# Fetching the next stage's weights behind the expert rows: a change to the seam between a sparse expert layer and the mixer after it

## The chip, the cores and the metric

The program runs on one core of one Trainium2 chip. The metric is device time in microseconds from start to end of one execution, as the median over several executions. All arithmetic is float32; large products split each float32 operand into a rounded upper part and the remainder (type fp32r), and multiply upper by upper, lower by upper and upper by lower.

## The reference, cut to what matters

Two transformer blocks over 512 tokens of width 1024, one after the other. At the seam that the change touches:

```
# first block, end
y = hier_moe(h, ...)                  # 32 experts, top 2 of one group: sum over picks of w * expert(h)
x = x + g_f * y
x = rms_norm(x, final_norm_w)
# second block, start
h = rms_norm_2(x, norm_mix_w) * (1.0 + scale) + shift
proj = h @ w_in_2                     # 7200 + 2048 columns: the mixer's input projection
```

## The kernel before, in words

Activations stand with features on the 128 partitions and tokens along the row: x is the tile xT, 8 feature tiles (KD) of 512 tokens; the 512 tokens are 4 token tiles (TT) of 128. Weights come as a stream of units of 512 KB (UNIT), numbered u. Order is written out by hand per engine; engines wait on counted semaphores.

**The experts.** They are worked in 16 pairs, p = 0 to 15. For a pair, TensorE turns 128 gathered token rows (`turn_rows`), multiplies by gate and up weights (`gate_up`, 8 units), turns the activation (`turn_act`) and multiplies by the down weights (`down(p)`, 4 units, in two halves into banks 4 and 5). `unit_done` counts finished units. Results of pairs 0 to 13 are scattered by token into y_dram in memory. Pairs 14 and 15 skip that: ScalarE scales and rounds them (`rows_up(p, half)`, tile y_up), VectorE makes the remainder (y_low), and TensorE picks them into token order, straight into the 8 banks (`to_tokens`, 32 matmuls on token_pick). ScalarE's `act_out(p)` moves the turned activation out of its bank; `down(p)` waits for it.

**The expert rows.** When pairs 0 to 13 are stored and the last down weights have landed, ScalarE issues eight transfers of 512 KB (`rows_back_in(tt)`, two per token tile, tile names hT, hT, late, arena): both picks' rows of each token. For each token tile ScalarE scales (`scaled_rows`), VectorE adds (semaphore y_picked, counted per token tile), and TensorE turns 8 blocks of 128x128 on top of the banks (matmuls with con as the moving side). When a bank n is complete (y_turned), VectorE adds it to xT (x_moe), ScalarE squares (norm_out_square), TensorE sums the squares (8 matmuls with norm_weight), ScalarE makes the reciprocal root (rstd), VectorE scales, ScalarE adds the shift and rounds (`act_shift_split`, tile mix_h_hi), VectorE makes the remainder (h_lo), and TensorE starts the mixer with `project_both` (dt_hi, hi_start). `spend` fills its wait with matmuls that nobody reads (bank<-con 128x512).

**The mixer's weights.** SyncE (SP) issues nearly all weight transfers on one queue, in program order; ScalarE's go on a second queue. The ring holds 6 units. Unit u is rounded by ScalarE (`act_upper` and `first_upper`, tiles hi_start, hi_con, hi_ring) and its remainder made by GpSimd (tile lo_ring). The mixer's first unit is MIX_FIRST = start = 226, the experts' first MOE_FIRST = 34. After the last down transfer, SP runs

```
for u in range(start, start + RING):
    sp.wait_ge(*at_count("unit_done", MOE_FIRST + ups_before(PAIRS - 3) + 2 + u - start + 1))
    sp.dma_start(ring[:, u % RING, :], w_d[u]).then_inc(S(f"landed{u % RING}"), 16)
```

and then waits for x_moe to store xT (x_kept_dram). `act_upper` waits for `landed` of its unit. ScalarE, like every engine here, works strictly in its written order.

Of the kernel before, what the change touches and what calls it, by code (L numbers as in the profile page):

```python
# [17 lines left out]
P = 128  # L18
# [260 lines left out]
def two_block_program(nc, x_d, w_d, mod_w_d, c_d, col_d, con_d, sma_d, lora_d, combine_d, h_d, y_d, x_kept_d, out_d):  # L279
    with ExitStack() as ctx:  # L280
        signals = {}

        def S(name):

            while name in GOES_ON:
                name = GOES_ON[name][0]
            if name not in signals:
                signals[name] = ctx.enter_context(nc.semaphore(name))
            return signals[name]
# [1329 lines left out]
        def first_uppers(act):  # L1619

            act.preload_act_table_set(LN_EXP)
            act.wait_ge(*at_count("unit_done", MIX_FIRST))
            for u in range(MIX_FIRST, MIX_FIRST + 5):
                act_upper(act, u)

        def dve_moe(dve, steps):
# [150 lines left out]
        def pe_sparse(pe, mm, flip, weights):  # L1777
# [87 lines left out]
            for n in (4, 5):  # L1865
                to_tokens(0, n)
                to_tokens(1, n)
            for tt in range(TT):
                pe.wait_ge(*at_count("y_picked", tt + 1))
                for n in range(KD):  # L1870
                    last = mm(bank[n][:, tt * P:tt * P + P], y_pick[tt][:, 0, n * P:n * P + P], ident, False, tt == TT - 1)
                    if tt == TT - 1:
                        last.then_inc(S("y_turned"), 1)

        def act_sparse(act):
            def rows_out(p, par):
# [13 lines left out]
            def act_out(p):  # L1890

                act.wait_ge(*at_count("act_turned", p + 1))
                act.activation(sparse_act, bank[3][:, 0:2 * P], ACT.Copy).then_inc(S("sparse_act"), 1)
# [14 lines left out]
            def rows_up(p, half):  # L1908
                if half == 0:
                    act.wait_ge(*at_count("sparse_down", p + 1))  # L1910
                else:
                    act.wait_ge(*at_count("unit_done", at["moe_units"] + downs_before(p) + 4))
                d = slice(half * 512, half * 512 + 512)
                act.activation(y_up_r[:, p - STORED, d], bank[4 + half][:, :], ACT.Identity, bias=column("zero"),
                               scale=slot_weight[:, p - STORED:p - STORED + 1]).then_inc(S("y_up"), 1)
# [6 lines left out]
            def first_upper(u):  # L1922
                act.wait_ge(*at_count("unit_done", MIX_FIRST - 4 if u < MIX_FIRST + 2 else MIX_FIRST))
                act_upper(act, u)

            def rows_back_in(tt):
                for j in range(2):
                    act.dma_start(y_pick[tt][:, j, :], y_d[j * T + tt * P:j * T + tt * P + P, :]).then_inc(S(f"picked{tt}"), 16)
# [4 lines left out]
                act.wait_ge(*at_count(f"y_stored{par}", 16 * STORED // 2))  # L1933
            act.wait_ge(*at_count(*moe_home(PAIRS - 1, PAIR_UNITS - 1)[1:]))
            rows_back_in(0)
            rows_up(STORED, 1)
            act_out(PAIRS - 1)
            for tt in range(1, TT):
                rows_back_in(tt)
            first_upper(MIX_FIRST)  # L1940
# [2 lines left out]
            rows_up(STORED + 1, 1)  # L1943
            for tt in range(TT):
                scaled_rows(tt)
            for u in range(MIX_FIRST + 2, MIX_FIRST + 5):
                first_upper(u)

        def dve_sparse(dve):
            def product(p, par):  # L1950
# [136 lines left out]
        def pe_mix2(pe, mm, flip, take, project, project_both, norm_added, rotation):  # L2087
# [86 lines left out]
            def dt_rows(k):  # L2174
# [4 lines left out]
                if k == KD - 1:  # L2179
                    last.then_inc(S("dt_done"), 1)  # L2180

            project_both([(("conv_a", 0, 0), ("conv_y", 2 * (TAPS - 1) + 1), 6), (("conv_b", 0, 0), ("conv_gate", 1), None)],
                         h_tiles, "norm_mix2_h", dt_rows, 3)
            out = take(("norm_out", "sum"), ("norm_out_std", 1))
            pe.wait_ge(*at_count("norm_out_added", KD - 1))
            mm(out[:, :], ones, x_square[:, 0, :]).then_inc(S("norm_out_sum"), 1)
# [811 lines left out]
        def act_shift_split(act, name, shift, upper_r):  # L2998

            for k in range(KD):  # L3000
                act.wait_ge(*at_count(name + "_scaled", k + 1))
                act.activation(upper_r[:, k, :], hT[:, k, :], ACT.Identity, bias=mod[:, shift + k:shift + k + 1]).then_inc(S(name + "_hi"), 1)  # L3002
                if k == 0 and name == "norm_mix":
                    for u in range(4, FIRST):
                        act_upper(act, u)

        def dve_lower(dve, name, shift, upper_r, k):

# [8 lines left out]
        def act_upper(act, u):  # L3017

            if u < FIRST:
                act.wait_ge(*at_count(f"landed{u}", 16))  # L3020
                act.activation(first_hi_r[:, u, :], first_w[:, u, :], ACT.Copy).then_inc(S("split_hi"), 1)
                return
            act.wait_ge(*at_count(f"landed{u % RING}", n_landed(u)))
            if MIX_FIRST + 5 <= u < MIX_FIRST + IN_UNITS:
                act.wait_ge(*at_count("unit_done", u - 2))
            elif u > FFN_FIRST:
                act.wait_ge(*at_count("unit_done", u - 2))
            elif u >= MIX_FIRST + IN_UNITS or FIRST + 2 <= u < MIX_FIRST:
                act.wait_ge(*at_count("unit_done", u - 1))
            act.activation(hi_unit(u), ring[:, u % RING, :], ACT.Copy).then_inc(S("split_hi"), 1)  # L3030
# [303 lines left out]
        def _(sp):  # L3334
# [145 lines left out]
            assert start == MOE_FIRST + MOE_UNITS and out_units % RING == 0  # L3480
            assert start % RING == MOE_FIRST % RING
            for u in range(start, start + RING):
                sp.wait_ge(*at_count("unit_done", MOE_FIRST + ups_before(PAIRS - 3) + 2 + u - start + 1))
                sp.dma_start(ring[:, u % RING, :], w_d[u]).then_inc(S(f"landed{u % RING}"), 16)
            for k in range(KD):
                sp.wait_ge(*at_count("x_moe", k + 1))
# [491 lines left out]
```

## Time and profile before

| what | value |
|---|---|
| median of 3 runs | 1769.72 us (1766.23 to 1772.58) |
| the profiled execution's own time | 1765.87 us |
| its span | 1764.1 us |
| TensorE busy | 1667.8 us, 95% |
| VectorE, ScalarE, GpSimd busy | 54%, 35%, 44% |
| mean granted TensorE clock | 0.984 |
| weights and other reads | 286.56 MB |

The profiled execution lies 3.9 us below the median of the three timed runs. The span runs from the first to the last instruction. The experts' stage runs to about 684 us, the seam to about 705 us, the mixer from there. A busy TensorE counts a matmul as busy from issue to its modelled end, so 95% is not 95% of its peak.

### The profile page before, as it was taken

What the parts mean: (1) busy time and instruction counts of PE and PEld (TensorE: products, weight loads), DVE (VectorE), ACT (ScalarE), POOL (GpSimd) and SP (SyncE); (2) the same over time, 40 slices, a digit from 0 to 9 for tenths busy, and PEclk for the clock granted to TensorE, in tenths of its full rate; (3) what the DMA queues carried; (4) which work ended last, traced back from release to release, by engine and by line L of the source; (5) the groups of instructions that cost most, each with busy time, mean ns of one, the idle gap of its engine ahead of it and who ended that gap; (6) DMA issues with size and microseconds to landing.
All of it is one profiled execution on the core that took longest, in us unless ns stands there. A gap on an engine that the chain in (4) does not pass through costs nothing. (4 is left out here: it accounts for less than half of the span.)

```text
span 1764.1 us, 26717 instructions
## 1 busy us (share of the span) xinstructions
PE 1667.8 (95%) x10750; PEld 1258.9 (71%) x10750; DVE 955.1 (54%) x1380; ACT 613.7 (35%) x1074; POOL 774.5 (44%) x389
## 2 busy tenths in 40 slices
PE   6999999998997888999999999899999999999998
PEld 4868678876332334778777776687887688888887
DVE  6796978554110114767888989765568422222112
ACT  4342833633322215434545544745223311111000
POOL 0442266351110112243342333544554488888884
PEclk9999999999998999999999999999999999999999
DMA  8926235456999996222222222113656232333332
GB/s 310 342 100 168 88 106 159 157 225 226 376 422 425 425 416 240 78 84 87 69 84 68 89 63 81 60 60 131 230 214 254 72 97 97 102 99 96 96 107 72
DMA packets 69127, 294.38 MB, mean 167 GB/s; under 512 B 9475, under 2 KB 9475, under 8 KB 56592
## 3 DMA queue, kind: packets, MB, share of 16 engines
q1 hardware_dynamic: 62528, 275.84, 43.9%
q10 hardware_dynamic: 2160, 8.91, 1.3%
q0 software_dynamic: 4320, 7.93, 1.2%
q8 instruction: 89, 1.46, 0.3%
q14 instruction: 30, 0.25, 0.1%
HBM read 286.56 MB, written 18.09 MB: 173 GB/s over the span
## 5 line engine op out<-in xcount | busy, mean ns | idle before, releaser
L3816 POOL TENSOR_TENSOR lo_ring<-ring,hi_ring 128x1024 fp32r<-128x1024 f32 x80 | 207.0, 2589 | 282.9 <-ACT hi_ring L3030 280.8
L3089 PE MATMUL bank<-h_lo,hi_ring 128*128 128x512 f32 x648 | 253.5, 391 | 0.0
L3089 PE MATMUL bank<-arena 64*64 64x64 f32 (+7 forms) x1736 | 196.8, 362 | 32.6 <-DMA arena<-weights_dram 28.3
L3089 PE MATMUL bank<-mix_h_hi,lo_ring 128*128 128x512 f32 x576 | 225.8, 392 | 0.0
L3089 PEld LDWEIGHTS bank<-arena 128*64 128x64 f32 (+2 forms) x1736 | 99.2, 146 | 117.3 <-issue 106.6
L3089 PE MATMUL bank<-mix_h_hi,hi_ring 128*128 128x512 f32 x416 | 165.7, 398 | 7.9 <-DVE lo_ring L2641 3.5
L2621 DVE SCALAR_TENSOR_TENSOR arena<-bank,col,arena 128x511 f32<-128x511 f32 (+14 forms) x240 | 156.5, 723 | 0.0
L3089 PEld LDWEIGHTS bank<-h_lo,hi_ring 128*128 128x128 f32 x648 | 122.5, 189 | 25.9
L3030 ACT ACTIVATE hi_ring<-ring 128x1024 fp32r<-128x1024 f32 x86 | 91.2, 1063 | 142.6 <-PE bank L3089 142.6
L3089 PE MATMUL bank<-ffn_h_hi,lo_ring 128*128 128x512 f32 x352 | 136.9, 389 | 0.0
L3089 PEld LDWEIGHTS bank<-mix_h_hi,lo_ring 128*128 128x128 f32 x576 | 109.0, 189 | 22.2 <-issue 0.5
L2923 DVE TENSOR_TENSOR arena<-arena,bank 128x512 f32<-128x512 f32 x22 | 15.1, 688 | 182.4 <-PE bank L3089 182.4
L3062 POOL TENSOR_TENSOR lo_ring<-ring,hi_ring 128x1024 fp32r<-128x1024 f32 x43 | 109.7, 2552 | 3.4
L3089 PEld LDWEIGHTS bank<-mix_h_hi,hi_ring 128*128 128x128 f32 x416 | 78.8, 189 | 28.1 <-issue 7.3
L2030 POOL DMA_INDIRECT y_dram<-arena,slot_table x14 | 14.1, 1008 | 184.1 <-DVE arena L1963 184.1
L3060 POOL TENSOR_TENSOR hi_ring<-ring,col 128x1024 fp32r<-128x1024 f32 x43 | 81.4, 1894 | 27.1 <-PE bank L3089 27.1
L3816 POOL TENSOR_TENSOR lo_ring<-ring,hi_con 128x1024 fp32r<-128x1024 f32 x16 | 41.3, 2584 | 117.6 <-ACT hi_con L3030 117.6
L3089 PE MATMUL bank<-ffn_h_hi,hi_ring 128*128 128x512 f32 x232 | 90.3, 389 | 0.0
L3661 DVE SCALAR_TENSOR_TENSOR arena<-arena,late 128x1024 f32<-128x1024 f32 x46 | 69.3, 1526 | 27.4 <-DMA arena<-mod_weights_dram 27.3
L2909 ACT ACTIVATE arena<-bank 128x512 f32<-128x512 f32 x22 | 13.2, 598 | 202.0 <-PE bank L3089 202.0
L3036 POOL TENSOR_TENSOR lo_ring<-ring,hi_ring_1a 128x1024 fp32r<-128x1024 f32 x10 | 33.6, 3361 | 110.2 <-ACT hi_ring_1a L3030 110.2
L1952 DVE TENSOR_TENSOR arena<-arena,bank 128x256 f32<-128x256 f32 x16 | 6.7, 421 | 135.1 <-ACT arena L1888 135.1
(492 smaller groups left out, 3929.3 us busy)
## 6 DMA issues: line engine op xcount, KB each, us to landing
ring<-weights_dram SPq DMA_DIRECT2D x200, 512.0 KB, 3.5
arena<-weights_dram SPq DMA_DIRECT2D x61, 1024.0 KB, 24.6
arena<-mod_weights_dram SPq DMA_DIRECT2D x54, 512.0 KB, 4.8
late<-mod_weights_dram SPq DMA_DIRECT2D x42, 512.0 KB, 4.2
ring<-weights_dram SPq DMA_DIRECT2D x15, 1024.0 KB, 27.8
hT<-weights_dram SPq DMA_DIRECT2D x10, 1024.0 KB, 28.9
late<-weights_dram SPq DMA_DIRECT2D x5, 1024.0 KB, 27.1
xT<-x_dram SPq DMA_DIRECT2D x4, 1024.0 KB, 5.8
```

The source lines that it names most:

```text
L1952: dve.tensor_tensor(sparse_prod, sparse_silu, bank[2 + 4 * par][:, 2 * P:4 * P], ALU.mult).then_inc(S("sparse_prod"), 1)
L2030: pool.indirect_dma_start(out=y_d, out_offset=bass.IndirectOffsetOnAxis(ap=slot_table[:, PAIRS + p:PAIRS + p + 1], axis=0), in_=y_rows[:, ...
L2621: dve.scalar_tensor_tensor(conv_y[:, k, back:T], u[:, 0:T - back], w, conv_y[:, k, back:T], ALU.mult, ALU.add).then_inc(S("conv_y"), 1)
L2909: act.activation(ffn_silu[:, n % 2, :], bank[at[("ffn_gate", n)]][:, :], ACT.Silu).then_inc(S("ffn_silu"), 1)
L2923: dve.tensor_tensor(ffn_act[:, n, :], ffn_silu[:, n % 2, :], bank[at[("ffn_up", n)]][:, :], ALU.mult).then_inc(S("ffn_act"), 1)
L3030: act.activation(hi_unit(u), ring[:, u % RING, :], ACT.Copy).then_inc(S("split_hi"), 1)
L3036: pool.tensor_tensor(ring_r[:, u % RING, :], ring[:, u % RING, :], hi_unit(u).bitcast(F32), ALU.subtract).then_inc(S("split"), 1)
L3060: pool.tensor_tensor(hi, w, column("zero").broadcast_to([P, UNIT]), ALU.add).then_inc(S("split_hi"), 1)
L3062: pool.tensor_tensor(ring_r[:, u % RING, :], w, hi.bitcast(F32), ALU.subtract).then_inc(S("split"), 1)
L3089: return pe.matmul(out, lhsT, rhs, start=start, stop=stop, skip_group_check=True)
L3661: dve.scalar_tensor_tensor(w, w, 1.0, silu_c2 if 48 <= i < MOD_OUT else silu_c, ALU.mult, ALU.mult, accum_out=mod[:, mod_column(i):mod_col ...
L3816: pool.tensor_tensor(ring_r[:, u % RING, :], ring[:, u % RING, :], hi_unit(u).bitcast(F32), ALU.subtract).then_inc(S("split"), 1)
```

## The change

Five edits, all at the seam:

1. SP's wait for the first six mixer units. Before, units 0 to 5 waited for 155 to 160 expert units, counted from MOE_FIRST. After, units 0 and 1 wait for 188 (`down(14)` done) and units 2 to 5 for 192 (`down(15)` done).
2. TensorE turns token tiles 2 and 3 together, feature tile by feature tile, after one wait for y_picked of all four tiles. Before, tile 2 was turned behind its own wait and tile 3 behind the next.
3. ScalarE does `act_out(15)` ahead of `rows_up(14, 1)` instead of behind it.
4. ScalarE rounds mixer units 3 and 4 inside `act_shift_split`, behind feature tiles 1 and 3, instead of ahead of the squares.
5. `spend` in front of the mixer does 2 matmuls instead of 3.

The diff (the branch for experts that overflow does not run here):

```diff
-            for u in range(MIX_FIRST, MIX_FIRST + 5):
+            for u in range(MIX_FIRST, MIX_FIRST + 3):
                 act_upper(act, u)
...
-            for tt in range(TT):
+            def picked_rows(n, *tiles):
+
+                for tt in tiles:
+                    last = mm(bank[n][:, tt * P:tt * P + P], y_pick[tt][:, 0, n * P:n * P + P], ident, False, tt == TT - 1)
+                if tt == TT - 1:
+                    last.then_inc(S("y_turned"), 1)
+
+            for tt in range(2):
                 pe.wait_ge(*at_count("y_picked", tt + 1))
                 for n in range(KD):
-                    last = mm(bank[n][:, tt * P:tt * P + P], y_pick[tt][:, 0, n * P:n * P + P], ident, False, tt == TT - 1)
-                    if tt == TT - 1:
-                        last.then_inc(S("y_turned"), 1)
+                    picked_rows(n, tt)
+            pe.wait_ge(*at_count("y_picked", TT))
+            for n in range(KD):
+                picked_rows(n, 2, 3)
...
             rows_back_in(0)
+            act_out(PAIRS - 1)
             rows_up(STORED, 1)
-            act_out(PAIRS - 1)
...
-            for u in range(MIX_FIRST + 2, MIX_FIRST + 5):
-                first_upper(u)
+            first_upper(MIX_FIRST + 2)
...
-                         h_tiles, "norm_mix2_h", dt_rows, 3)
+                         h_tiles, "norm_mix2_h", dt_rows, 2)
...
+                if k in (1, 3) and name == "norm_mix2":
+                    act.wait_ge(*at_count("unit_done", MIX_FIRST))
+                    act_upper(act, MIX_FIRST + 3 + k // 2)
...
-                sp.wait_ge(*at_count("unit_done", MOE_FIRST + ups_before(PAIRS - 3) + 2 + u - start + 1))
+                sp.wait_ge(*at_count("unit_done", MOE_FIRST + downs_before(PAIRS - 2) + 4 if u < start + 2 else start))
```

TensorE's rows at the seam, before: the turns of token tiles 0 and 1 (hT), 2 (late) and 3 (arena), then the sums of squares (norm_weight), then the filling matmuls.

```order
1110 L3089 MATMUL bank<-con,hT 128x128 x16
1111 L3089 MATMUL bank<-con,late 128x128 x8
1112 L3089 MATMUL bank<-con,arena 128x128 x8
1113 L1533 UNCONDITIONAL_BRANCH
1114 L3089 MATMUL bank<-arena,norm_weight 128x512 x8
1115 L3089 MATMUL bank<-con 128x512 x3
```

And the same place in the changed kernel:

```order
1110 L3099 MATMUL bank<-con,hT 128x128 x16
1111 L3099 MATMUL bank<-con,late 128x128
1112 L3099 MATMUL bank<-con,arena 128x128
...
1125 L3099 MATMUL bank<-con,late 128x128
1126 L3099 MATMUL bank<-con,arena 128x128
1127 L1533 UNCONDITIONAL_BRANCH
1128 L3099 MATMUL bank<-arena,norm_weight 128x512 x8
1129 L3099 MATMUL bank<-con 128x512 x2
```

The eight turns of tile 2 now stand between those of tile 3, so behind the wait for tile 3's rows; one filling matmul is gone.

ScalarE's rows before, from the last `rows_up` of pair 14 to the shift (L1914 rows_up, L1893 act_out, L3030 rounding of a unit, L1919 scaled_rows, L3610 squares, L3002 shift):

```order
242 L1914 ACTIVATE y_up<-bank,col,arena 128x512
243 L1893 ACTIVATE arena<-bank 128x256
...
252 L1919 ACTIVATE late<-late,col,arena 128x1024
253 L1919 ACTIVATE arena<-arena,col 128x1024
254 L3030 ACTIVATE hi_con<-ring 128x1024
255 L3030 ACTIVATE hi_ring_51<-ring 128x1024 x2
256 L1595 UNCONDITIONAL_BRANCH
257 L3610 ACTIVATE arena<-xT 128x512 x8
258 L2970 ACTIVATE rstd<-bank,col 128x512
259 L2972 ACTIVATE rstd<-rstd 128x512
260 L3002 ACTIVATE mix_h_hi<-hT,mod 128x512 x8
```

And after (the same lines, moved by 7 to 10):

```order
241 L1901 ACTIVATE arena<-bank 128x256
242 L1922 ACTIVATE y_up<-bank,col,arena 128x512
...
252 L1927 ACTIVATE arena<-arena,col 128x1024
253 L3040 ACTIVATE hi_con<-ring 128x1024
...
255 L3620 ACTIVATE arena<-xT 128x512 x8
...
258 L3009 ACTIVATE mix_h_hi<-hT,mod 128x512 x2
259 L3040 ACTIVATE hi_ring_51<-ring 128x1024
260 L3009 ACTIVATE mix_h_hi<-hT,mod 128x512 x2
261 L3040 ACTIVATE hi_ring_51<-ring 128x1024
262 L3009 ACTIVATE mix_h_hi<-hT,mod 128x512 x4
```

act_out stands ahead of rows_up, and two roundings have moved from ahead of the squares to between the shifts. SP's rows are the same in number and order; only what the six ring transfers wait for differs.

## Rows read from the trace of the kernel before

**Rows 1.** TensorE's rows of the timeline: start us, us, operation, idle before, releaser
```profile
666.54 5.35 PE L3089 MATMUL bank<-arena 128*64 128x512 f32 x16 [3.70 <-DMA arena<-weights_dram]
673.38 3.65 PE L3089 MATMUL bank<-arena 128*64 128x512 f32 x16 [1.12 <-ACT arena L1893]
...
684.37 1.95 PE L3089 MATMUL bank<-con,hT 128*128 128x128 f32 x16
686.50 2.05 PE L3089 MATMUL bank<-con,hT 128*128 128x128 f32 x16 [0.19 <-DVE hT L2001]
689.03 2.05 PE L3089 MATMUL bank<-con,late 128*128 128x128 f32 x16 [0.47 <-DVE late L2001]
691.48 2.05 PE L3089 MATMUL bank<-con,arena 128*128 128x128 f32 x16 [0.40 <-DVE arena L2001]
693.61 7.10 PE L3089 MATMUL bank<-arena,norm_weight 128*128 128x512 f32 x16
700.55 2.75 PE L3089 MATMUL bank<-con 128*128 128x512 f32 x6
704.61 0.42 PE L3089 MATMUL bank<-mix_h_hi,dt_hi 128*32 128x512 f32 x1 [1.31 <-DVE h_lo L3010]
```

**Rows 2.** SP's, ScalarE's and VectorE's rows of the same timeline
```profile
654.59 1.05 SPq L3424 DMA_DIRECT2D arena<-weights_dram  x1
675.67 1.06 ACT L3030 ACTIVATE hi_start<-ring 128x1024 fp32r<-128x1024 f32 x1 [2.55 <-issue]
680.33 1.24 ACT L1919 ACTIVATE hT<-hT,col,arena 128x1024 f32<-128x1024 f32 x1 [1.31 <-DMA hT<-y_dram]
688.87 1.24 ACT L1919 ACTIVATE arena<-arena,col 128x1024 f32<-128x1024 f32 x1 [1.21 <-DMA arena<-y_dram]
690.14 1.28 DVE L2001 SCALAR_TENSOR_TENSOR arena<-arena 128x1024 f32<-128x1024 f32 x1 [1.17 <-ACT arena L1919]
692.01 5.36 DVE L2004 SCALAR_TENSOR_TENSOR xT<-bank,mod,xT 128x512 f32<-128x512 f32 x8 [0.58 <-PE bank L3089]
692.86 5.18 ACT L3610 ACTIVATE arena<-xT 128x512 f32<-128x512 f32 x8
706.58 0.72 ACT L3002 ACTIVATE mix_h_hi<-hT,mod 128x512 fp32r<-128x512 f32 x1 [0.60 <-DVE hT L2991]
```

**Rows 3.** DMA issues of single stretches: KB each, us from issue to landing
```profile
arena<-weights_dram SPq DMA_DIRECT2D x1, 1024.0 KB, 16.5
...
ring<-weights_dram SPq DMA_DIRECT2D x1, 512.0 KB, 24.5
...
arena<-y_dram ACTq DMA_DIRECT2D x1, 512.0 KB, 13.9
```

**Rows 4.** Ring and y_dram by tile: count, ns min/median/max of an issue, first and last start us
```profile
L3484 SPq DMA_DIRECT2D ring<-weights_dram x6: 432/449/2613, 655.7 to 658.2; - x6
...
L1928 ACTq DMA_DIRECT2D hT<-y_dram x4: 327/394/455, 671.2 to 672.7; - x4
...
L1928 ACTq DMA_DIRECT2D arena<-y_dram x2: 498/562/627, 674.4 to 674.9; - x2
```

**Rows 5.** Busy time by stretch: from:to, us, engines, clock, DMA share, GB/s
```profile
661.00:669.00 8.00, 4.30 (x18) 1.53 (x16) 0.42 (x1) 1.94 (x3) 0.00 (x0) 0.89 1.02 418
671.00:672.00 1.00, 1.00 (x7) 0.19 (x3) 0.33 (x1) 0.00 (x0) 0.00 (x0) 1.00 0.43 176
674.00:683.00 9.00, 9.00 (x41) 5.86 (x38) 2.78 (x3) 4.58 (x5) 4.76 (x2) 1.00 1.02 393
685.00:686.00 1.00, 1.00 (x11) 1.00 (x11) 0.83 (x1) 0.13 (x1) 0.00 (x0) 1.00 0.11 45
687.00:688.00 1.00, 1.00 (x11) 1.00 (x11) 0.32 (x1) 0.65 (x1) 0.00 (x0) 1.00 0.06 25
667.22:670.63 3.41, 3.41 (x10) 1.19 (x8) 0.06 (x1) 0.78 (x1) 0.00 (x0) 0.50 0.85 347
704.61:721.00 16.39, 16.39 (x71) 11.52 (x72) 14.30 (x25) 4.35 (x6) 0.00 (x0) 1.00 0.00 1
```

## The prediction

> **What bounds the kernel now.** I first read the busy shares: TensorE at 95% is the engine to follow, so a wait of TensorE moves the end one for one unless something later absorbs it. Then I read TensorE's rows of the timeline through the seam [rows 1]. The reader is to see a chain with little slack. The turn of token tile 3 starts at 691.48, released by VectorE's sum, which ends at 690.14 + 1.28 = 691.42. I call that moment T. The last turn ends at 693.53, the sums of squares start at 693.61 and run 7.10 us without a break, and the first mixer matmul starts at 704.61. Between 704.61 and 721 TensorE is busy all 16.39 us [rows 5], so what T loses, the end loses.
>
> What sets T? Behind it stand ScalarE's scaling (688.87 to 690.11) and, ahead of that, a transfer: `arena<-y_dram` is named as its releaser [rows 2]. The second transfer of tile 3 was issued at 674.95 and took 13.9 us: it landed at 688.8 [rows 3, 4]. So the seam is bound by the landing of the last expert rows, and the change acts on just that.
>
> Now the transfers. The last down weights were issued at 654.59 and took 16.5 us: landed 671.1 [rows 2, 3]. The six mixer units stand behind them in the same queue; the last, issued at 658.2, took 24.5 us: landed 682.7 [rows 3, 4]. A transfer is done when its slowest of 16 DMA engines is. The shares show how unequal they are [rows 5]: full from 661 to 669, 0.43 in 671 to 672, full again from 674 to 683, then 0.11 and 0.06. One engine in 16 is 0.06. At the end a single late engine carries the last rows. After 671.1 this engine moved its share of six mixer units and eight row transfers, 14 in all, in 688.8 - 671.1 = 17.7 us: 1.26 us each. The others had moved most of their mixer share before 671, while nothing else wanted them.
>
> **The change, part by part.**
>
> *SP's wait.* It moves six transfers, 3.15 MB, out of 655 to 671, where 15 of 16 DMA engines work them off early, into the time of the rows. Units 0 and 1 go when `down(14)` ends, 671.9, 0.7 us behind the first row issue at 671.2 [rows 1, 4]. Units 2 to 5 go when `down(15)` ends, 673.38 + 3.65 = 677.0, less 0.4 us for edit 3. What do the rows lose or gain? The late engine gets nothing off its load: before, 14 shares stood between 671.1 and the last landing. After, the last down weights land at 671.1 as before (they stand ahead of the mixer units in the queue either way), and then the same 14 shares follow. It also waits about 1.6 us for the first row to arrive: the rate in 671 to 672 is down to 176 GB/s, and full rate is there by 674 [rows 5]; I take 672.7. All the other engines now have 14 shares too. By the engine: 672.7 + 14 x 1.26 = 690.3. By the total: 14 x 0.524 = 7.34 MB at the 393 GB/s of 674 to 683 [rows 5] is 18.7 us: 691.4. I take 690.8, so the last rows land **2.0 us later**. Only mixer units that finish after the last row wouldn't count. Units 2 to 5 have data from about 678.6. By then 5.9 us have gone, 4.6 shares, of which two are mixer units and 2.6 are rows; 5.4 rows are left. Served in turn, four units and four rows take 8 shares, to 688.9, and the last 1.4 rows follow. The mixer units are through before the last row. Is it in turn? The late engine shows it: it worked on both from 671 on, with mixer units landing until 682.7, and needed 6.1 us more for 5 of its rows at 1.2 each. So three rows went through beside the units, neither queue first.
>
> The Trainium skill (DMA: Bandwidth & Descriptors, Queues, rings and completion order) says that each DMA engine takes packets in turn from the queues that have work for it, and (Issuing engines are not separate DMA queues) that transfers interleave whichever engine issued them. This speaks against the edit, and the late engine's rows agree with it. If instead the earlier issue went first, the landing would be 672.7 + 10 x 1.26 = 685.3; that is the bound below.
>
> With T at 693.4, the PE side is idle: its work through tile 1 ends about 688.5 (before, 684.15 for `to_tokens`, two turns of 2.05 [rows 1]). ScalarE's rounding of units 0 and 1 (675.67 before [rows 2]) will wait about 1 us for landings, which holds `rows_up(15)`; that eats slack that TensorE has.
>
> *Tiles 2 and 3 together.* Before, tile 2 was turned at 689.03 while tile 3's rows were on their way: 2.05 us, free. After, it stands behind T. TensorE's sums of squares, which bound the stretch (7.10 us of its own work against 5.36 on VectorE and 5.18 on ScalarE [rows 1, 2]), start after 16 turns instead of 8. Before: 693.61 - 691.42 = 2.2 us behind T. After: 4 us. **+1.8 us**. If rows came early enough that TensorE never waited for tile 3, this would cost 0; it can't gain, since VectorE's 0.67 us per feature tile is slower than two turns (0.51) and the sums are slower still (0.88).
>
> *The clock.* The wait for all four tiles leaves TensorE idle from 688.5 to 693.4, 4.9 us. Before, its gaps here were 0.2 to 0.5. What does such a gap cost? The stall of 3.70 us ahead of 666.54 was followed by the granted clock at 0.50, the lower level (1.2 GHz), from 667.22 to 670.63 [rows 1, 5]. The same 16 matmuls took 5.35 us there and 3.65 at the higher level [rows 1]: a fall costs 1.7 us. Nothing excludes two in a row (3.4), or one whose low stretch lies partly in the gap (0). I take **+1.7 us**.
>
> *act_out ahead.* Down(15) starts some 0.4 us earlier (its matmuls waited 1.12 us for it [rows 1]). It ends at a TensorE that then waits for rows: 0. *Roundings moved.* ScalarE's square run started at 692.86 right at VectorE's first x_moe, so nothing was held [rows 2]; 0. Between shifts ScalarE idles 0.60 us per feature tile; a rounding of 1.06 us pushes one shift by under 0.5, and TensorE needs about 2.05 us per feature tile there (16.39 us for eight [rows 5]), more than the 1.3 of VectorE: 0, cover gone only over 0.7 us. GpSimd has until 721 for those units. *One filling matmul less.* The gap ahead of 704.61 grows from 1.31 by 2.75/3 = 0.9 to 2.2 us. The start is set by h_lo, so 0; at worst another fall, 1.7.
>
> **Sum:** 2.0 + 1.8 + 1.7 = +5.5 us on 1765.9, so 1771.4 on the scale of the profiled run. The median of the timed runs is 3.9 us above that run, within their scatter of 6 us. I take 1768.5, nearer the median, as the level of before: the forecast is 1774. The rivals' times go by the same level.
>
> **Rivals.**
>
> *Rows go first, no loss.* If rows landed by 685.3 to 688, T would be at 688.5, TensorE's own limit. The sums would start at 688.4 + 4 and end 693.61 - 692.4 = 1.2 us earlier than before: about -1.3 us, 1767.2. For it: the rows are issued before units 2 to 5. Against: the in-turn reading above, and the shares. Deciding point: the last row landing before the last mixer unit. This also bounds what the seam edits can gain.
>
> *Two falls, or a fall at the fill as well.* 2.6 (landing at 691.4) + 1.8 + 3.4 + 1.7 = +9.5, 1778. For it: idle of 4.9 us is longer than any gap near the seam, and the fill is shorter. Against: the gap of 1.31 cost nothing.
>
> *Faster.* The 3.70 us stall ahead of down(14) [rows 1] waits for weights that land while DMA engines are full (418 GB/s, share 1.02, 661 to 669 [rows 5]), and most of that traffic is mixer units. If taking these away let the late engine's last expert weights through sooner, the stall and its fall would go: -3.7 - 1.7 = -5.4, less the costs at the seam if rows also start that much earlier: about -4 to -7, the sum of the stall and the -1.3 of the rival above at the far end; 1763. It decides if down(14) starts before 664.5. Against: the last expert weights stand ahead in the queue, and the late engine's pace is about 1.2 us per row alone (688.8 back to 682.7) and 1.26 in company, so it isn't slowed by the others.
>
> *The delay doesn't bite:* the rows land within 0.5 us of before and no fall follows: +1.8 to +2.3, 1770.5.
>
> **Chances.** Over 0.3% (5.3 us) is about what a measurement of this kernel can tell from no change. The forecast mechanism (+3.7 to +7.2) 0.50, split about half over and half under the bound. Two falls 0.15, slower. Delay doesn't bite 0.15, same. Rows first 0.10, same. Faster 0.10, of which 0.08 over the bound. Slower 0.40, same 0.52, faster 0.08. Range: the likeliest case's own is 1770 to 1778; to hold 8 in 10 it takes in the rivals down to 1767 and up to 1779.
>
> **What the profile after would show.** Right: last y_dram landing at 690 to 691.5; near-equal DMA engines, so shares stay near 1 to the end; a gap of about 5 us ahead of the turns of late and arena; 32 records of turns, 4 us, behind T; a granted clock of 0.50 within them or the sums; ring transfers landing in 6 to 11 us. Wrong: y_dram landing before 688.8 (sharing isn't in turn, or the late engine wasn't late by load), the stall ahead of 666.54 gone, or TensorE idle under 2 us ahead of T.

## The result, and the profile after

The change made the kernel slower. Seven executions of each kernel, on one chip: before 1768.78 us (1766.23 to 1772.58), after 1778.36 us (one disturbed execution took 9441 us; the other six lie from 1772.31 to 1779.74, and the ratio goes by them). The ratio is 1.0050, with a 95% interval of 1.0033 to 1.0067: +8.8 us, between +5.8 and +11.9. The forecast was 1774, within 1767 to 1779. Of my chances, no change by more than 0.3% held 0.52 and slower 0.40; it is slower. The profiled execution of after took 1774.97 us, with a span of 1773.3 against 1764.1, a mean granted clock of 0.981 against 0.984, and TensorE busy for 1671.8 us, 94%.

Two profiled executions differ by a few us in the experts' stage, whatever the kernel: the first row transfer is issued anywhere from 671.2 to 681.2 us in the traces shown here. So I compare one stretch, cut so that this scatter is outside: from the issue of the first row transfer to SP's next ring transfer behind the six, which goes when the mixer's first unit is used up. Before it is 671.2 to 720.9, 49.7 us. After it is 671.75 to 729.65, 57.9 us: +8.2 of the span's 9.2. Of the rest, 0.55 us is the later issue of the first row and 0.4 the tail behind the stretch.

TensorE after, in the same columns as [rows 1]:

```profile
667.08 5.35 PE L3099 MATMUL bank<-arena 128*64 128x512 f32 x16 [3.71 <-DMA arena<-weights_dram]
673.47 3.65 PE L3099 MATMUL bank<-arena 128*64 128x512 f32 x16 [0.67 <-ACT arena L1901]
...
681.83 0.50 PE L3099 MATMUL bank<-token_pick,y_up 128*128 128x512 f32 x1 [1.75 <-DVE y_low L1987]
...
687.14 3.73 PE L3099 MATMUL bank<-con,hT 128*128 128x128 f32 x32
695.58 0.78 PE L3099 MATMUL bank<-con,late 128*128 128x128 f32 x2 [4.71 <-DVE arena L2008]
...
700.88 7.03 PE L3099 MATMUL bank<-arena,norm_weight 128*128 128x512 f32 x16
707.75 1.89 PE L3099 MATMUL bank<-con 128*128 128x512 f32 x4
711.81 0.42 PE L3099 MATMUL bank<-mix_h_hi,dt_hi 128*32 128x512 f32 x1 [2.17 <-DVE h_lo L3020]
```

The stall ahead of down(14) is unchanged, 3.71 us against 3.70 in [rows 1]. At the turns TensorE now waits 4.71 us, where it waited 0.40. The sums start at 700.88 instead of 693.61 and the mixer at 711.81 instead of 704.61.

What it waited for stands in the rows of the other engines (as [rows 2]):

```profile
672.47 6.45 SPq L3494 DMA_DIRECT2D ring<-weights_dram  x6
...
675.18 0.96 ACTq L1936 DMA_DIRECT2D arena<-y_dram  x2
...
679.26 1.06 ACT L3040 ACTIVATE hi_start<-ring 128x1024 fp32r<-128x1024 f32 x1 [5.38 <-DMA ring<-weights_dram]
...
692.97 1.24 ACT L1927 ACTIVATE arena<-arena,col 128x1024 f32<-128x1024 f32 x1 [3.05 <-DMA arena<-y_dram]
694.24 1.28 DVE L2008 SCALAR_TENSOR_TENSOR arena<-arena 128x1024 f32<-128x1024 f32 x1 [3.00 <-ACT arena L1927]
...
711.67 0.75 DVE L2998 SCALAR_TENSOR_TENSOR hT<-xT,gain,rstd 128x512 f32<-128x512 f32 x1
712.61 2.70 POOL L3826 TENSOR_TENSOR lo_ring<-ring,hi_ring 128x1024 fp32r<-128x1024 f32 x1 [14.87 <-ACT hi_ring L3040]
713.00 2.86 DVE L2998 SCALAR_TENSOR_TENSOR hT<-xT,gain,rstd 128x512 f32<-128x512 f32 x1
...
717.64 2.47 POOL L3826 TENSOR_TENSOR lo_ring<-ring,hi_ring 128x1024 fp32r<-128x1024 f32 x1 [2.33 <-ACT hi_ring L3040]
717.76 2.89 DVE L2998 SCALAR_TENSOR_TENSOR hT<-xT,gain,rstd 128x512 f32<-128x512 f32 x1
```

The six ring transfers are issued from 672.47 on, among the rows. Unit 0 was on its way for 6.7 us. ScalarE's rounding of it has 5.38 us of idle time ahead of it; up to 675.18 + 0.96 = 676.14 ScalarE was issuing row transfers, so that 3.1 us of these are the wait for unit 0. The last rows were ready at 692.94, and T, the end of VectorE's last sum, came at 694.24 + 1.28 = 695.52. The last five rows show what I had not reckoned with: two of VectorE's eight scalings in the mixer's first stretch take 2.86 and 2.89 us instead of 0.75, each beside an instruction of GpSimd that started just ahead of it.

The transfers, as in [rows 3]:

```profile
arena<-y_dram ACTq DMA_DIRECT2D x1, 512.0 KB, 17.3
...
ring<-weights_dram SPq DMA_DIRECT2D x1, 512.0 KB, 13.8
```

The last row transfer took 17.3 us instead of 13.9, and the last ring transfer 13.8 instead of 24.5; it was issued at 678.49 and landed at 692.3, ahead of the last rows.

The stretches, in the columns of [rows 5]:

```profile
661.00:669.00 8.00, 4.22 (x18) 1.65 (x20) 0.42 (x1) 1.94 (x3) 0.00 (x0) 0.96 0.66 278
674.00:683.00 9.00, 7.25 (x33) 4.13 (x30) 1.43 (x2) 3.02 (x4) 2.52 (x2) 1.00 1.01 412
689.00:690.00 1.00, 1.00 (x11) 1.00 (x11) 0.05 (x1) 0.92 (x1) 0.00 (x0) 1.00 1.01 414
691.00:692.00 1.00, 0.00 (x0) 0.00 (x0) 0.24 (x1) 0.00 (x0) 0.00 (x0) 1.00 0.11 45
695.64:699.05 3.41, 3.41 (x16) 3.41 (x17) 2.03 (x3) 1.22 (x2) 2.10 (x1) 0.50 0.18 71
712.70:716.12 3.42, 3.42 (x9) 2.17 (x9) 3.42 (x3) 0.71 (x2) 2.61 (x1) 0.50 0.00 0
711.81:729.65 17.84, 17.84 (x71) 12.33 (x72) 17.48 (x24) 5.83 (x8) 5.16 (x2) 0.90 0.00 1
```

All DMA engines are now full until 690, where one engine in 16 was left by 687 before. And still the last rows come on one or two engines: the share is 0.11 between 691 and 692. Within the stage, the granted clock falls to 0.50, the lower level of 1.2 GHz, twice, at 695.64 in the turns and at 712.70 in the mixer. The stretch that took 16.28 us before takes 17.84.

The stage by its four pieces (the first ends with T; before, the first mixer matmul to the seventh ring transfer is 720.89 - 704.61):

| piece | before | after | more |
|---|---|---|---|
| first row issued to T | 20.22 | 23.77 | +3.55 |
| T to the start of the sums | 2.19 | 5.36 | +3.17 |
| sums to the first mixer matmul | 11.00 | 10.93 | -0.07 |
| first mixer matmul to the seventh ring transfer | 16.28 | 17.84 | +1.56 |

### The profile page after: what moved, and what is told of

Its sections match the earlier page's. It is cut to its first block and busy times, and to the rows that moved or that the text cites. A ratio compares the mean times of both kernels' runs of the same rounds, so it can differ in the third digit from the quotient of the medians.

```text
span 1773.3 us, 26713 instructions
## 1 busy us (share of the span) xinstructions
PE 1671.8 (94%) x10748; PEld 1262.2 (71%) x10748; DVE 959.2 (54%) x1380; ACT 613.0 (35%) x1074; POOL 770.9 (43%) x389
## 5 line engine op out<-in xcount | busy, mean ns | idle before, releaser
L3671 DVE SCALAR_TENSOR_TENSOR arena<-arena,late 128x1024 f32<-128x1024 f32 x46 | 62.3, 1367 | 33.9 <-DMA arena<-mod_weights_dram 33.6
```

Of the source, the lines that this page charges most:

```text
L3671: dve.scalar_tensor_tensor(w, w, 1.0, silu_c2 if 48 <= i < MOD_OUT else silu_c, ALU.mult, ALU.mult, accum_out=mod[:, mod_column(i):mod_col ...
```

## The experiments

The theory in which they were made: three costs stand one behind the other (a later landing by shared DMA engines; tile 2's turns and a clock fall behind T; GpSimd blocking VectorE's scalings). The rival: one edit makes nearly all of it, and the others are hidden behind it. So each edit was undone by itself in the changed kernel, and made by itself in the kernel before. All are compared by the same stretch and pieces. In the table: the median (executions) and the ratio to the kernel before, timed anew beside each group of runs, with its 95% interval; the stage; the landing of the last row behind the first row's issue; and the second and fourth piece. Edit 3 was not tested by itself.

| kernel | median | ratio | stage | landing | T to sums | mixer piece |
|---|---|---|---|---|---|---|
| before | 1768.78 (7) | | 49.7 | 17.6 | 2.19 | 16.28 |
| after | 1778.36 (7) | 1.0050 [1.0033, 1.0067] | 57.9 | 21.2 | 5.36 | 17.84 |
| edit 1 undone | 1774.38 (12) | 1.0014 [1.0001, 1.0026] | 54.4 | 17.7 | 5.36 | 17.85 |
| edit 2 undone | 1775.87 (9) | 1.0031 [1.0017, 1.0045] | 52.9 | 19.7 | 2.14 | 17.56 |
| edit 4 undone | 1776.14 (12) | 1.0031 [1.0017, 1.0045] | 58.5 | 21.8 | 5.31 | 17.84 |
| edit 5 undone | 1777.16 (5) | 1.0038 [1.0026, 1.0051] | 58.4 | 21.9 | 5.36 | 17.56 |
| edit 1 alone | 1771.20 (10) | 1.0016 [0.9997, 1.0036] | 55.7 | 21.0 | 3.63 | 16.29 |
| edit 2 alone | 1770.93 (10) | 1.0015 [0.9998, 1.0031] | 52.5 | 17.4 | 5.36 | 16.26 |
| edit 4 alone | 1771.49 (10) | 1.0010 [0.9998, 1.0022] | 50.6 | 17.4 | 2.14 | 17.57 |
| edit 5 alone | 1771.22 (1) | | 49.4 | 17.4 | 2.19 | 16.28 |

The medians alone would not carry this study: the runs of one kernel spread by 8 us and more, and none of the three single edits that were timed in rounds can be told from no change by them. The stages of two profiles of the same kernel agree within 0.3 us, for before and for after.

### How well one trace speaks for its kernel

Both kernels were profiled once more, unchanged.

> The kernel before, profiled once more, to see how far one profile can be trusted. Theory: what lies behind the first row transfer repeats (last row 17.4 to 17.7 us behind it, stage 49.7 within 0.2), and the executions differ in when the experts' stage ends (row transfers issued anywhere from 671 to 681). Rival: the stage itself scatters by microseconds, and the differences of single profiles say little.

> The changed kernel, profiled once more. Theory: last row 21 to 22 us behind the first issue, stage 57 to 58.5, the two long scalings of 2.9 us again, the sums 5.3 us behind VectorE's last sum. Rival: the one profile was a bad draw, stage under 55.

Measured: before again, stage 49.4, landing 17.4, T to sums 2.19, mixer 16.26. After again, 57.8, 21.1, 5.36, 17.84, with the two long scalings of 2.86 and 2.89 us. The spans moved far more, 1769.6 and 1780.9. So a difference of 6 us in the span needn't be the kernel's. The second and the fourth piece repeat within 0.02 us. The landing scatters more than the two pairs show: it was 17.4 to 17.7 in the six traces without edit 1, but 21.0 to 21.9 in five with it and 19.7 in a sixth, edit 2 undone, though edits 2, 4 and 5 do not touch the row transfers. So a difference of a few tenths of a us between the stages of two kernels that both have edit 1 says nothing, and for them the pieces are compared.

### Edit 1, the wait of SP

Undone in after:

```diff
-                sp.wait_ge(*at_count("unit_done", MOE_FIRST + downs_before(PAIRS - 2) + 4 if u < start + 2 else start))
+                sp.wait_ge(*at_count("unit_done", MOE_FIRST + ups_before(PAIRS - 3) + 2 + u - start + 1))
```

> The changed kernel with SP's wait for the six mixer units as before (edit 1 undone, edits 2 to 5 kept). Theory: the last expert rows land late because they share the DMA engines with the mixer units. Then here the last row transfer should take about 14 us again (17.2 in the changed kernel), VectorE's last sum of expert rows should end about 4 us earlier, and the kernel should be 4 to 6 us faster than the changed one, near 1773, with 2 to 4 us left over the kernel before (turns behind the wait, GpSimd and VectorE blocking each other). Rival: the order of the turns and the clock make the loss by themselves; then the rows come earlier but the kernel stays within 2 us of the changed one.

And alone in before, the same two lines the other way round.

> The kernel before with the new wait of SP alone (edit 1). Stage time is taken from ScalarE's first row transfer to SP's seventh ring transfer: 49.7 us before, 57.9 in the changed kernel. Theory: sharing the DMA engines makes the last row land about 3.6 us later than before, and because tile 2 is still turned ahead of the wait, the sums start 2.2 us behind VectorE's last sum and little falls on the clock: stage 53 to 54, up to 55 with a fall. Rival: the order of the turns, not the landing, is the cause: stage within 1 us of 49.7.

The landing follows this edit: 17.7 us without it, 21.0 with nothing but it, against 17.6 and 21.2 in before and after. That is 3.4 to 3.5 us, on both sides. In edit 1 alone TensorE also waits longer for tile 3, since the last rows of tile 2 landed at 689.1 and those of tile 3 at 694.0, 4.9 us apart instead of 2.5:

```profile
691.74 2.05 PE L3089 MATMUL bank<-con,late 128*128 128x128 f32 x16
696.64 3.79 PE L3089 MATMUL bank<-con,arena 128*128 128x128 f32 x16 [2.85 <-DVE arena L2001]
```

Tile 2 is turned in the wait, tile 3 behind a gap of 2.85 us, and the clock falls there, for 6.8 us:

```profile
696.04:702.86 6.82, 6.21 (x20) 4.67 (x21) 5.91 (x9) 6.49 (x10) 6.56 (x3) 0.50 0.57 219
```

The turns take 3.79 us instead of 2.05, and the sums to the mixer 12.2 instead of 11.0. The stage grows by 6.0 us, to 55.7, more than the 53 to 55 expected: 3.4 of landing, the rest, 2.7, of the clock. So the edit costs on its own, and it brings its own clock fall.

### Edit 2, the turns of tiles 2 and 3

Undone in after (each tile again behind its own wait), and alone in before:

```diff
-            def picked_rows(n, *tiles):
...
-            for tt in range(2):
+            for tt in range(TT):
                 pe.wait_ge(*at_count("y_picked", tt + 1))
                 for n in range(KD):
-                    picked_rows(n, tt)
-            pe.wait_ge(*at_count("y_picked", TT))
-            for n in range(KD):
-                picked_rows(n, 2, 3)
+                    last = mm(bank[n][:, tt * P:tt * P + P], y_pick[tt][:, 0, n * P:n * P + P], ident, False, tt == TT - 1)
+                    if tt == TT - 1:
+                        last.then_inc(S("y_turned"), 1)
```

> The changed kernel with token tile 2 turned behind its own wait as before (edit 2 undone). Theory: tile 2's turn hides under tile 3's rows again and cuts the idle stretch of TensorE ahead of them from 4.7 us to under 3; the sums of squares start about 2.2 us behind VectorE's last sum instead of 5.4: 1.8 us for the turn and up to 1.4 for the granted clock. The kernel should be 1.8 to 3.2 us faster than the changed one, near 1775.5. Rival: the turns are only moved within a wait that the rows set: no change within 0.5 us.

> The kernel before with the turns of tiles 2 and 3 together alone (edit 2). Theory: 1.8 us for the eight turns behind the last rows, and since TensorE is then idle for about 3 us ahead of them, perhaps a fall of the clock of 1.4 us more: stage 51.5 to 53. Rival: the interleaved turns let VectorE start sooner and cost nothing: stage 49.7 within 0.5.

Edit 2 undone, TensorE:

```profile
694.26 2.05 PE L3091 MATMUL bank<-con,late 128*128 128x128 f32 x16 [1.21 <-DVE late L2000]
699.15 2.05 PE L3091 MATMUL bank<-con,arena 128*128 128x128 f32 x16 [2.83 <-DVE arena L2000]
```

The piece from T to the sums goes back to 2.14 us, and the 2.05 us of the last turn is the higher level of the clock. Edit 2 alone gives 5.36, behind a gap of 2.93 us. So +3.2 us are this edit's. No run has the turns together without a fall; with the 1.8 us that I reckoned for the turns, an estimate, 1.4 are left for the clock. The gap of 2.83 us in edit 2 undone had no fall behind it and the one of 2.85 in edit 1 alone had one: the length of a gap doesn't decide by itself. One thing differs in edit 2 undone beyond the edit: in this trace units 0 and 1 were issued at 675.87, ahead of the first row at 676.85, and the last row landed 19.7 behind it. So of this kernel only the second and the fourth piece are read.

### Edit 4, the roundings between the shifts

Undone in after, and alone in before:

```diff
-            first_upper(MIX_FIRST + 2)
+            for u in range(MIX_FIRST + 2, MIX_FIRST + 5):
+                first_upper(u)
...
-                if k in (1, 3) and name == "norm_mix2":
-                    act.wait_ge(*at_count("unit_done", MIX_FIRST))
-                    act_upper(act, MIX_FIRST + 3 + k // 2)
```

> The changed kernel with ScalarE's rounding of mixer units 3 and 4 ahead of the squares as before (edit 4 undone). In the changed kernel two of VectorE's scalings took 2.86 and 2.89 us instead of 0.74, just while GpSimd made the remainders of these two units. Theory: the two engines block each other there; without the move these two take 0.74 again, and project_both (first mixer matmul to the seventh ring transfer of SP) goes from 17.8 us to 16.3 to 17.0. The kernel 0 to 1.5 us faster than the changed one (part of the stall hides under a low granted clock). But the two roundings then stand ahead of the squares, where VectorE reads the banks: no blocking. Rival: the long scalings have another cause: they stay.

> The kernel before with the two roundings moved into the shift alone (edit 4). Theory: GpSimd makes the remainders of units 3 and 4 just beside VectorE's scalings, two of these take 2.9 us instead of 0.74, and project_both takes about 17.5 us instead of 16.3: stage near 51. Rival, as I had predicted: TensorE's own pace of 2.05 us per feature tile covers it, stage 49.7.

Edit 4 alone, VectorE's third scaling and GpSimd:

```profile
709.44 2.73 POOL L3818 TENSOR_TENSOR lo_ring<-ring,hi_ring 128x1024 fp32r<-128x1024 f32 x1 [11.72 <-ACT hi_ring L3032]
709.83 2.88 DVE L2990 SCALAR_TENSOR_TENSOR hT<-xT,gain,rstd 128x512 f32<-128x512 f32 x1
```

VectorE's instruction starts 0.39 us behind GpSimd's and ends 0.54 us behind its end (709.44 + 2.73 = 712.17; 709.83 + 2.88 = 712.71). That is 0.2 us less than the 0.74 that it takes by itself: nearly all of its work came when GpSimd was through. With edit 4 undone all eight scalings take 0.74 to 0.75 us. The mixer's first stretch, up to the seventh ring transfer, in edit 4 alone, then in edit 4 undone, then in edit 5 undone:

```profile
708.63:726.20 17.57, 16.65 (x71) 11.29 (x72) 17.22 (x23) 5.83 (x8) 5.20 (x2) 1.00 0.00 1
```

```profile
721.78:739.62 17.84, 17.84 (x71) 12.34 (x72) 14.30 (x25) 4.35 (x6) 0.00 (x0) 0.90 0.00 1
```

```profile
715.16:732.72 17.56, 16.63 (x71) 11.29 (x72) 17.21 (x23) 5.83 (x8) 5.19 (x2) 1.00 0.01 1
```

With the roundings there and the clock at 1.00 the stretch is 17.57 us, VectorE busy for 17.22 of it: it has become the bound, and the roundings cost 17.57 - 16.28 = 1.3 us. Without them and with a clock fall it is 17.84, with VectorE at 14.30: the fall costs 1.6. In after both are there and the stretch is 17.84 too: the one hides the other. That is why undoing edit 4 takes nothing off this piece of the changed kernel, where I had expected 16.3 to 17.0 us, while the edit alone costs 1.3 us.

The Trainium skill (SBUF — State Buffer, SBUF: two separate sides) says that VectorE and GpSimd share one pair of ports as an exclusive lock, held for a whole instruction by whichever starts first, and that it binds a VectorE instruction with two operands in SBUF (where the tiles stand; the banks stand elsewhere) against a GpSimd instruction that reads SBUF. The rows agree: these scalings read xT and rstd, GpSimd reads ring and hi_ring, and the scalings end 2.1 us late. VectorE's x_moe sums, which read one operand from a bank, ran at 0.67 us each beside GpSimd in before (5.36 for eight at 692.01 [rows 2], GpSimd busy from 693.62 to 698.32).

### Edit 5, one filling matmul

```diff
-                         h_tiles, "norm_mix2_h", dt_rows, 2)
+                         h_tiles, "norm_mix2_h", dt_rows, 3)
```

> The changed kernel with three filling matmuls again (edit 5 undone). In the changed kernel the gap ahead of the first mixer matmul was 2.17 us and the granted clock fell to 0.50 at 712.7, 1 us behind it. Theory: the shorter fill brings that fall; with the third matmul back the gap is 1.3 us, no fall follows, and project_both is up to 1.7 us shorter, less what VectorE's blocked scalings then show: 0 to 1.5 us faster. Rival: the fall comes of the gap of 4.7 us further ahead, whatever the fill: the clock still falls, no change.

> The kernel before with two filling matmuls for three (edit 5 alone). Theory: the gap ahead of the first mixer matmul is 2.2 us and is followed by a fall of the clock, project_both 17.9 us instead of 16.3, stage 51.3. Rival: a gap of 2.2 us is too short by itself (the fall in the changed kernel needed more): stage 49.7.

Edit 5 alone, TensorE at the mixer's start and the stretch behind it:

```profile
709.23 0.42 PE L3089 MATMUL bank<-mix_h_hi,dt_hi 128*32 128x512 f32 x1 [2.17 <-DVE h_lo L3010]
```

```profile
709.23:725.51 16.28, 16.28 (x71) 11.44 (x72) 14.30 (x25) 4.36 (x6) 0.00 (x0) 1.00 0.00 1
```

The gap is the 2.17 us of after, and no fall follows, as the rival of this run said; nor does one in edit 2 undone, where the gap is the same. In after, in after again, with edit 1 undone and with edit 4 undone the same gap has a fall behind it. In those four the clock had fallen in the turns as well. With three filling matmuls again (edit 5 undone) only the fall in the turns is left. Edits 1 and 2 alone had a fall in the seam and the gap of 1.31 us, and no second fall. So in the traces here the second fall came only with both, the shorter fill and a fall in the seam ahead of it; why is not shown. In the changed kernel itself undoing the edit takes only 0.3 us off the piece (17.56 against 17.84), since the blocked scalings then set the stretch.

### Two versions that came out of it

If sharing is what delays the rows, the mixer units should not run beside them. The first version keeps before's early transfers for units 0 and 1, holds units 2 to 5 until ScalarE has scaled the third tile's rows, and takes edit 3 along:

```diff
                 sp.wait_ge(*at_count("unit_done", MOE_FIRST + ups_before(PAIRS - 3) + 2 + u - start + 1))
+                if u >= start + 2:
+                    sp.wait_ge(*at_count("y_scaled", TT - 1))
```

> A version meant to keep what is good in the idea: the kernel before, with act_out ahead of rows_up (edit 3), mixer units 0 and 1 fetched as before, and units 2 to 5 only when ScalarE has scaled token tile 2's rows, so that they run behind the last rows and not ahead of them or beside them. Theory: the late DMA engine has 4 shares less ahead of the rows, the last row lands 12 to 13 us after the first issue instead of 17.6, and TensorE's own work through tile 2 becomes the bound: sums of squares start 1.2 to 1.6 us earlier, stage 48.1 to 48.5, and the kernel 0.1% faster, too little for the timed runs to settle. Rival: the rows do not speed up, since the late engine is late by itself: stage 49.3 to 49.7.

ScalarE's issue of the first rows, its scaling of the last ones and its last rounding, then TensorE's sums:

```profile
677.55 0.90 ACTq L1930 DMA_DIRECT2D hT<-y_dram  x2
...
691.73 1.24 ACT L1921 ACTIVATE arena<-arena,col 128x1024 f32<-128x1024 f32 x1 [1.78 <-DMA arena<-y_dram]
...
696.97 1.06 ACT L3032 ACTIVATE hi_ring<-ring 128x1024 fp32r<-128x1024 f32 x1 [0.21 <-DMA ring<-weights_dram]
```

```profile
698.69 7.10 PE L3091 MATMUL bank<-arena,norm_weight 128*128 128x512 f32 x16 [1.28 <-DVE xT L2006]
```

The last row landed at 691.7, 14.2 us behind the first issue instead of 17.6 (12 to 13 were expected), and the stage was 48.4. But ScalarE stands in its roundings of units 2 to 4 until 698.03, ahead of the squares, so the sums waited 1.28 us (the row names VectorE's xT, but its first sum had ended long before; what came last was ScalarE's first square, begun at 697.93). The second version puts the roundings of units 3 and 4 behind the squares of feature tiles 2 and 5, where GpSimd's part is over before the scalings begin:

```diff
+                if k in (2, 5):
+                    act_upper(act, MIX_FIRST + 3 + k // 3)
```

> The version with units 2 to 5 fetched behind the rows (c1_units_between), where now ScalarE rounds units 3 and 4 behind the squares of feature tiles 2 and 5 instead of ahead of all squares: in c1 the last rounding ended at 698.03 and held the first square, and TensorE waited 1.28 us for it. Theory: the sums start about 1.2 us earlier behind VectorE's last sum, the roundings in between cost TensorE 0.3 to 0.6 us of waits within the sums, and GpSimd's remainders end before VectorE's scalings begin, so that none of these is blocked: stage 47.6 to 48.1 against 48.4 in c1 and 49.4 to 49.7 before; the kernel 0.1 to 0.15% faster than before. Rival: GpSimd still works when the scalings begin, one of them takes about 2 us longer, and the stage is 48.4 or more.

TensorE's turns, then GpSimd's part of units 3 and 4 and VectorE's first scalings:

```profile
687.82 3.73 PE L3090 MATMUL bank<-con,hT 128*128 128x128 f32 x32
691.39 1.95 PE L3090 MATMUL bank<-con,late 128*128 128x128 f32 x16
693.18 1.95 PE L3090 MATMUL bank<-con,arena 128*128 128x128 f32 x16
```

```profile
697.36 4.85 POOL L3821 TENSOR_TENSOR lo_ring<-ring,hi_ring 128x1024 fp32r<-128x1024 f32 x2 [2.58 <-ACT hi_ring L3031]
703.90 1.41 DVE L2992 SCALAR_TENSOR_TENSOR hT<-xT,gain,rstd 128x512 f32<-128x512 f32 x2 [3.95 <-ACT rstd L2973]
```

Now TensorE waits for no row at all: its turns run without a gap, so by this trace an earlier landing would bring nothing more. GpSimd ends at 702.21, the scalings start at 703.90 and take 0.7 us each. The stage is 47.5 us, 1.9 to 2.2 less than in the two profiles of before. Both versions hold edit 3 too, so what of this is its part is not shown. In time: the first version 1766.85 us (12 executions) against 1769.61, ratio 0.9988 [0.9972, 1.0003]; the second 1765.49 (12) against 1768.64, ratio 0.9985 [0.9969, 1.0001]. Both intervals reach 1, so a gain over the kernel before is likely by the trace and not settled by the times. Over the changed kernel the second version is 10 us shorter by the stage.

## Why the prediction was right, and where it was not

The mechanism was right, and it decided the sign of the sum: in-turn sharing delays the last rows, the turns of tile 2 stand behind T, a clock fall follows. The range held the time with little to spare: the likeliest case's own range ended at 1778, and 1778.36 lies inside only because the range was widened to 1779 for the rival of two falls. By its own steps:

- **SP's wait, +2.0 us: the right kind, mis-sized.** Measured +3.55 in after and +3.4 in edit 1 alone. For the sum I had the late engine's load (690.3) and the total over the rate (691.4) as bounds. By the total the mass of the data was indeed through just ahead of 691, where the share is down to 0.11. But the last row landed at 692.9, behind both bounds. I had taken the late engine's lag for load left from before 671, which the change evens out. Some 1.5 us of lag are there even behind a level start: no transfer ran from 671.5 to 672.5 (DMA share 0.00).
- **Rounding of unit 0 waits about 1 us: it waited 3.1.** It began at 679.26 instead of 675.67, 3.1 us behind ScalarE's last row issue. It held `rows_up(15)`, and TensorE stalled 1.75 us at 681.83, so that its turns of tiles 0 and 1 began at 687.14 instead of 684.37 [rows 1]. It cost nothing only because the wait for the rows was longer. Had these come in time, it would have been the next limit; no run shows that.
- **Tiles 2 and 3 together, +1.8, and one clock fall, +1.7: as forecast.** Together 3.17 us measured against 3.5; the gap ahead was 4.71 against 4.9.
- **Roundings moved, 0: this step failed.** I argued that TensorE's pace covers ScalarE's delay. It does; but I followed the roundings only to the engine that they stand on, and not to GpSimd, whose part follows each of them. That part moved beside VectorE's scalings and blocked them: 1.3 us alone. The kernel before had the hint, in a row that I did not read:

```profile
693.62 4.70 POOL L3816 TENSOR_TENSOR lo_ring<-ring,hi_ring 128x1024 fp32r<-128x1024 f32 x2
```

```profile
697.40 0.93 DVE L2982 SCALAR_TENSOR_TENSOR gain<-mod,col 128x8 f32<-128x8 f32 x1
```

An instruction of 8 elements per partition took 0.93 us, until GpSimd was through at 698.32; in after, with GpSimd idle, it took 0.17.

- **One filling matmul less, 0, at worst another fall of 1.7: the worst case came.** The second fall is there in after, worth 1.6, and it lies on top of the blocked scalings, so that both together cost 1.56.
- **act_out ahead, 0:** down(15) waited 0.67 us for it instead of 1.12; not tested by itself in either direction.

The sum by measured terms is 3.55 + 3.17 + 1.56 - 0.07 = 8.2 us against my 5.5. The rival of two falls came true in part: the fall at the fill is its last term, and its time of 1778 is nearly the median measured. That closeness is partly luck: of its two falls in a row in the seam one came, the landing was later than its 2.6 us, and the blocked scalings were not in it. I gave it 0.15, because the gap of 1.31 us had cost nothing; in the traces here the gap of 2.17 us cost something only behind a fall in the seam. "Rows go first" is refuted: the last ring transfer landed at 692.3, ahead of the last rows at 692.9. So is "faster": down(14) started at 667.08, with its stall of 3.71 us, though the mixer's traffic was gone from the stretch ahead of it (share 0.66 over 661 to 669, instead of 1.02 [rows 5]). So the mixer's traffic doesn't make that stall. Nor was most of the traffic there the mixer's, as I had it: without the mixer's units the rate over 661 to 669 is still 278 GB/s of 418. "The delay doesn't bite" is refuted by the 3.4 us of edit 1 alone.

Of the signs that I had named for being right, the gap of about 5 us, the full DMA engines, the turns behind T and the clock at 0.50 all came; the last rows landed later than the 690 to 691.5 that I gave, and the ring transfers took up to 13.8 us instead of 6 to 11.

What stays open: why one or two DMA engines are late even from a level start (a packet of 16 KB of the instruction queue ran at 685 to 686, beside the rows, on an engine that the trace doesn't name), and what exactly decides whether the clock falls behind a gap of 2.2 or 2.8 us. No experiment took these apart.

## What to carry to other kernels

Transfers that were queued early, while most DMA engines had slack, cost little here; moved in beside the urgent ones, six of them delayed the last urgent one by 3.4 us. When an instruction is moved, follow what it releases on the other engines too, and look there for an engine that shares something with the one that is now the pace. And where medians spread by more than the effect, cut out the stage in the trace at two events that the change doesn't touch and compare its pieces.

## What the runs showed of the hardware that I had not expected

- One or two DMA engines trail the others by about 1.5 us over the rows' stretch even behind a level start: a share of 0.00 at 671.5 to 672.5, of 1.01 at 689 to 690 and of 0.11 at 691 to 692, and the last row at 692.9.
- A VectorE instruction with both operands in SBUF (128x512 float32, 0.74 us) takes 2.86 to 2.89 us beside a GpSimd instruction of 2.5 to 2.7 us that started ahead of it.
- The clock falls are not a function of the gap alone. The gap of 2.17 or 2.18 us at the fill had one behind it in four traces and none in two; one of 2.85 us at the turns had one, one of 2.83 us had none. A fall of 3.4 us in the seam or the mixer cost about 1.4 to 1.6 us. The one in edit 1 alone lasted 6.8 us and cost 2.7.
